# Spatial evictions after the fills of h2, in pairs, and four smaller moves in a two-layer diffusion trunk on eight cores

### What is the reference?

```python
h = rmsnorm(x, norm_pre[l]) * (1 + scale) + shift
# l = 0: attention over all latent and cached keys, plus multi-scale pooling, each times SiLU(its gate)
# l = 1, mixer_c:
u, v, gate = jnp.split(h @ w_in, 3, axis=-1)          # 1024 -> 3 x 1024
u = gelu(u)
v = layernorm(gelu(v), ln_g, ln_b)
sv = einsum('gpq,bnqgc->bnpgc', w_s, v in chunks of 128 positions) + b_s
out = (u * sv * silu(gate)) @ w_out
x = x + gate_l * rmsnorm(out, norm_post[l])
```

### What was edited?

Seven places, no instruction more or less on DVE, ACT, POOL and SP, and the same matmuls on PE:

1. PE, blocks with a successor: `spatial` 0 stands after the third `gate_c`, 1 after the fourth, and 2 to 7 in pairs ahead of the three `u_next`. In the last block the pairs stand after the second, third and fourth `gate_c`.
2. DVE: `mix_c` is cut into `mix_in` (the eviction) and `mix_out` (the product), and these are issued in pairs (`mix_pair`: in, in, out, out). In blocks with a successor all four pairs stand after the fills of h2 and the fourth `gate_u`.
3. PE: the first tile of `out_two` goes over the channel groups k outside and the two column halves inside, and waits for each group by itself (`out_two_first`) instead of for all eight.
4. DVE: `x1_rows` of tile 2 stands ahead of `v_norm` of tile 3, `x1_rows` of tile 3 behind it, and `x1_norm` of tile 1 behind both.
5. ACT and POOL: the square and the root of the layer-0 output of tile 2 (m + 2) stand ahead of the square of x1 of tile 1 and, on POOL, ahead of the root of v of tile 3.
6. DVE, beginning of stage 2: `mix_b(NB - 1)` three rounds later.
7. SP: the first loads of stage 3 eight rounds sooner.

```diff
-                if n == NR - 6:
+                if n == NR - 14:
...
+            def out_two_first(b):
+                g = group()
+                for k in range(8):
+                    pe.wait_ge(s_mt, 8 * b + k + 1)
+                    for nb in range(2):
+                        ins = pe.matmul(GRP[g][:, nb * 512:(nb + 1) * 512], us[:, k, 0:128],
+                                        Wc[:, k, nb * 512:(nb + 1) * 512], start=(k == 0), stop=(k == 7))
+                ins.then_inc(s_w2, 1)
+                freed[GN[g]] = (s_w2f, 4 * b + 1)
...
-                gate_c(b, 0)
-                gate_c(b, 1)
-                spatial(b, 0)
-                gate_c(b, 2)
-                spatial(b, 1)
+                for i in range(3):
+                    gate_c(b, i)
+                    if not more and i >= 1:
+                        spatial(b, 2 * i - 2)
+                        spatial(b, 2 * i - 1)
+                if more:
+                    spatial(b, 0)
                 gate_c(b, 3)
-                spatial(b, 2)
                 if more:
+                    spatial(b, 1)
                     turn_x1(b + 1)
...
                     u_first(b + 1)
...
+                    for i in range(1, 4):
+                        spatial(b, 2 * i)
+                        spatial(b, 2 * i + 1)
+                        u_next(b + 1, i)
...
+                out_two_first(b)
+                for t in range(1, 4):
                     out_two(b, t)
...
-                if r == first_end + 1:
+                if r == first_end + 4:
                     mix_b(NB - 1)
...
+            def mix_pair(b, j):
+                mix_in(b, j)
+                mix_in(b, j + 1)
+                mix_out(b, j)
+                mix_out(b, j + 1)
...
                 if rows:
                     x1_norm(b + 1, 0)
+                    x1_rows(b + 1, 2)
                 v_norm(b, 3)
                 if rows:
+                    x1_rows(b + 1, 3)
                     x1_norm(b + 1, 1)
-                    x1_rows(b + 1, 2)
-                    x1_rows(b + 1, 3)
                     x1_norm(b + 1, 2)
```

More of the change, by code:

```diff
@@ L1035, in out_two @@
                 n = 4 * b + t
-                if t == 0:
-                    pe.wait_ge(s_mt, 8 * b + 8)
                 for nb in range(2):
@@ L1067, in tensor_program @@
                     out_one(b + 1, 3)
-                gate_c(b, 0)
-                gate_c(b, 1)
-                spatial(b, 0)
-                gate_c(b, 2)
-                spatial(b, 1)
+                for i in range(3):
[5 more added lines that the diff above has]
+                    spatial(b, 0)
                 gate_c(b, 3)
-                spatial(b, 2)
                 if more:
+                    spatial(b, 1)
                     turn_x1(b + 1)
-                spatial(b, 3)
-                if more:
                     u_first(b + 1)
[L1080 to L1090, removed]
+                    for i in range(1, 4):
+                        spatial(b, 2 * i)
+                        spatial(b, 2 * i + 1)
+                        u_next(b + 1, i)
+                else:
+                    for j in range(4, 8):
+                        spatial(b, j)
+                out_two_first(b)
+                for t in range(1, 4):
                     out_two(b, t)
@@ L1307, in scalar_program @@
                 if rows:
+                    out_square(m + 2)
                     x1_square(m + 1)
-                    out_square(m + 2)
                     out_square(m + 3)
@@ L1695, in gate_u, with mix_in @@
                                 in1=uT[:, 2 * i:2 * i + 2, :], op=ALU.mult).then_inc(s_us, 1)
-            def mix_c(b, j):
+            def mix_in(b, j):
                 n = 8 * b + j
@@ L1705, in mix_c, with mix_out @@
                                        op0=ALU.mult, op1=ALU.add).then_inc(s_sve, 1)
+            def mix_out(b, j):
+                n = 8 * b + j
                 v.wait_ge(s_sve, n + 1)
@@ L1763, in vector_program @@
                 gate_u(b, 1)
-                mix_c(b, 0)
+                if not more:
+                    mix_pair(b, 0)
                 gate_sg(b, 2)
                 gate_u(b, 2)
-                mix_c(b, 1)
                 if more:
                     even_fill2(b + 1, 0)
+                else:
+                    mix_pair(b, 2)
                 gate_sg(b, 3)
@@ L1773, in vector_program @@
                 gate_u(b, 3)
-                for j in range(2, 8):
-                    mix_c(b, j)
+                for j in range(0 if more else 4, 8, 2):
+                    mix_pair(b, j)
                 for t in range(4):
@@ L1952, in gpsimd_program @@
                     root_one(0, m + 1, s_wq3, s_wr)
-                    root_one(1, m + 1, s_x1q, s_x1r)
+                    root_one(0, m + 2, s_wq3, s_wr)
                 v_root(b, 3)
                 if rows:
-                    root_one(0, m + 2, s_wq3, s_wr)
+                    root_one(1, m + 1, s_x1q, s_x1r)
                     root_one(0, m + 3, s_wq3, s_wr)
```

### What did one profiled run look like?

One profiled execution on the slowest core, in us unless ns is written; L12 is line 12 of the kernel. 1 busy time (PEld: TensorE's weight loads), 2 busy tenths in 40 slices (PEclk: granted clock), 3 DMA queues, 4 the chain that ended last, 5 costly groups with the idle time before them and its releaser, 6 DMA issues.

```text
span 1941.6 us, 36061 instructions; the slowest of 8 cores (1935.4 to 1941.6 us)
## 1 busy us (share of the span) xinstructions
PE 1814.8 (93%) x12721; PEld 922.4 (48%) x12721; DVE 929.9 (48%) x1388; ACT 1021.8 (53%) x1350; POOL 361.0 (19%) x570
## 2 busy tenths in 40 slices
PE   1899999979999999999999989999999999999996
PEld 0544545435555555555555544444444444444442
DVE  7256666532333333211111145566675676766756
ACT  1465556467777777777777743333343333333421
POOL 1134545350000000000000021213122131231210
PEclk9999999999999999999999999999999999999997
DMA  9845443227654344110100050203112032030211
GB/s 254 205 143 140 143 144 120 86 65 185 143 112 104 75 107 116 55 36 13 39 10 7 10 157 1 87 23 109 54 56 87 22 109 87 23 104 18 75 44 44
DMA packets 62001, 165.60 MB, mean 85 GB/s; under 512 B 8706, under 2 KB 26114, under 8 KB 61570
## 3 DMA queue, kind: packets, MB, share of 16 engines
q1 hardware_dynamic: 56546, 149.41, 25.2%
q0 software_dynamic: 5280, 13.90, 5.0%
q10 hardware_dynamic: 2, 0.01, 0.0%
HBM read 131.82 MB, written 45.36 MB: 91 GB/s over the span
## 4 chain that ended last, share of the span: by engine, by line
PE 72%; DVE 9%; issue 6%; POOL 6%; DMA 3%; ACT 2%; DVEq 0%; SPq 0%; POOLq 0%; ACTq 0%
PE ps_D L902 13%; PE ps_B L732 5%; PE ps_A L732 5%; PE ps_C L836 4%; PE ps_A L836 4%; PE ps_B L836 4%; POOL sb_rt L1798 3%; PE ps_D L722 3%; PE ps_A L1040 3%; PE ps_C L846 3%; PE ps_A L846 2%; PE ps_B L846 2%; PE ps_B L1040 2%; PE ps_C L1040 2%; DVE sb_sg L1685 2%
## 5 line engine op out<-in xcount | busy, mean ns | idle before, releaser
L902 PE MATMUL ps_D<-sb_KR,sb_P 128*128 128x129 bf16 x4416 | 302.8, 220 | 0.3 <-ACT sb_P L1096 0.3
L902 PEld LDWEIGHTS ps_D<-sb_KR,sb_P 128*128 128x128 bf16 x4416 | 260.9, 97 | 79.8 <-issue 74.5
L1096 ACT ACTIVATE sb_P<-ps_C 128x1024 bf16<-128x1024 f32 x187 | 190.9, 1021 | 65.4 <-PE ps_C L846 61.2
L1096 ACT ACTIVATE sb_P<-ps_A 128x1024 bf16<-128x1024 f32 x185 | 188.9, 1021 | 66.8 <-PE ps_A L846 65.7
L1096 ACT ACTIVATE sb_P<-ps_B 128x1024 bf16<-128x1024 f32 x180 | 183.7, 1021 | 57.9 <-PE ps_B L846 55.8
L1796 POOL TENSOR_SCALAR sb_rt<-sb_ms 128x1 f32<-128x1 f32 x120 | 48.7, 406 | 886.3 <-ACT sb_sq L1097 765.2
L836 PE MATMUL ps_C<-sb_QA,sb_KT 128*128 128x512 bf16 x374 | 111.5, 380 | 8.5 <-DVE sb_onT L1538 7.4
L836 PE MATMUL ps_A<-sb_QA,sb_KT 128*128 128x512 bf16 x370 | 109.9, 378 | 4.0 <-ACT sb_P L1096 1.8
L1798 POOL TENSOR_TENSOR sb_rt<-sb_rt,sb_mhalf 128x1 f32<-128x1 f32 x160 | 108.5, 678 | 23.7
L732 PE MATMUL ps_A<-sb_hT,sb_W_in 128*128 128x512 bf16 x480 | 108.5, 379 | 0.5 <-ACT sb_W_in L1096 0.5
L836 PE MATMUL ps_B<-sb_QA,sb_KT 128*128 128x512 bf16 x360 | 106.9, 378 | 2.0 <-DVE sb_R L1595 1.1
(11 more groups left out here) (240 smaller groups left out, 3018.2 us busy)
## 6 DMA issues: line engine op xcount, KB each, us to landing
sb_X<-xs SPq DMA_DIRECT2D x32, 512.0 KB, 9.3
sb_adar<-w_adaT SPq DMA_DIRECT2D x32, 512.0 KB, 6.4
sb_Y<-xs SPq DMA_DIRECT2D x32, 512.0 KB, 5.2
ys<-sb_Y SPq DMA_DIRECT2D x32, 512.0 KB, 3.1
sb_adas<-w_adaT SPq DMA_DIRECT2D x16, 512.0 KB, 12.0
sb_Wi<-w_inc POOLq DMA_DIRECT2D x8, 768.0 KB, 9.7
sg_d<-sb_sgA SPq DMA_DIRECT2D x10, 512.0 KB, 5.1
qa_d<-sb_qab SPq DMA_DIRECT2D x10, 512.0 KB, 3.1
```

The costliest lines, as they stand in the source:

```text
L902: ins = pe.matmul(DbO[:, c // 2, c % 2, 0:129], pb[:, half * 512 + c * 128:half * 512 + (c + 1) * 128], KR[:, 2 * d["pair"] + half, 0:129] ...
L1096: return act.activation(out=out, in_=in_, func=func, scale=scale, bias=bias)
```

### How fast was the old version?

| what | us |
|---|---|
| runs shown: lowest, median, highest of 3 | 1964.19, 2026.07, 2113.96 |
| the profiled execution, its own time | 1943.21 |
| its span, slowest core (core 3) | 1941.6 |
| spans of the eight cores | 1935.4 to 1941.6 |
| PE busy in the span | 1814.8 (93%) |
| DVE, ACT, POOL busy | 929.9, 1021.8, 361.0 |
| mean granted clock of PE, core 3 | 0.982 |

### What was predicted before the run?

PE, busy 93% of the span, was taken as the bound, leaving its waits and clock to gain, chiefly in stage 3. 42.8 + 0.4 + 5.5 + 2.2 + 3.6 = 54.5 us off 1943.2 gave 1888.7, range 1872 to 1902.

### Did it help?

The kernel now needs 3.5% less time.

The changed kernel took 1892.5, 1893.5 and 1895.2 us, the kernel before 1961.1 and 1964.2 beside it; the ratio is 0.9649, 95% interval [0.9621, 0.9677]. All ratios in what follows are likewise against executions of the kernel before beside them. Executions in which all cores of a die are slowed for a long time came with most of the kernels here; the comparisons leave them out. Profiled execution against profiled execution the gain is smaller: 1943.2 to 1892.5, 50.7 us, a ratio of 0.974. The forecast was 1888.7, a gain of 54.5. So two things are to be explained: where the 50.7 us come from, and why other executions show nearly 70.

What follows compares the result with a forecast made beforehand.

Steps and rivals of the forecast that it cites:

- The steady block: Stage 3, moves 1 to 5: a block takes 73.85 us against 79.2, 5.35 gained eight times, 42.8 us.
- rival B: Stage 3: DVE stays late (roots), waits reach 3 us, clock falls; 31 us back, 1920; chance 0.12.
- Does that wait cost clock?: Stage 3, u_first's new wait of 1.15 us: no clock loss counted, as block 0's u_first ran in 3.61 us.
- rival A: Stage 3: the 1.15 us wait still costs u_first full clock; 15.2 us back, 1903.9; chance 0.14.
- Rivals B and C: C: stage 3 evictions, all after the fourth gate_u, become the bound; 1973, with the clock 1988; chance 0.04.
- Rival D: Moves 6 and 7: other waits fully replace both; 5.8 us back, 1894.5; counted within the forecast's 0.69.
- Block 0 and the last block: Stage 3's ends: 0.4 us from block 0, about 5.5 us (2 to 7) from the last block.
- Move 7: First product of stage 3: earlier loads remove PE's 2.24 us wait for the mix; 2.2 us gained, between 0 and 2.2.
- Move 6: Start of stage 2: the 7.39 us wait shrinks, two new waits appear; 3.6 us gained, between 0 and 8.9.

### Why was the prediction right, and where it was wrong?

*The steady block* was right in size and shape: 42.8 us predicted, 41.9 measured; waits of 0, 1.15 and 0 us at the second turn, u_first and the pairs, as forecast, and by the forecast's chain of turn, fill and gate_sg. What makes DVE early enough was weighed wrongly. The forecast counted about 2 us for the roots of tile 2, which its rival B calls the weak link, and about 3 for the two mixes; the run without moves 4 and 5 shows them worth 0.95 us a block, the run without moves 1 to 3 shows the mixes between the gate steps worth 2.45. The two overlap: alone, moves 1 to 3 gain 42 - 7.6 = 34 us and moves 4 and 5 gain 42 - 19.6 = 22, together 42. Two slips of the forecast changed no result: the earlier trace rows show no dip of the clock, its loss stands in the earlier trace rows alone; and a group with two spatial products takes PE 3.9 us (1360.76 to 1364.66), where the forecast has 3.7.

*Does that wait cost clock?* It does not, so rival A is out: eight u_first of 3.61 behind two turns and 1.15 us, and in the run without moves 4 and 5 behind 1.70 to 1.96. The Trainium skill, TensorE: Matmul & The Clock Gate, section "Part 4: PE-mode transpose", says that transposes do not count as busy for the clock the way other matmuls do; these rows do not bear out that the turns ahead of the wait cost anything here, as two turns and the wait, 3.1 us in all (1354.21 to 1357.31), left u_first at 3.61. What the forecast took for granted, that a wait of 2.6 us loses the clock, came true in only half of the blocks once the wait at the second turn was gone.

*Rivals B and C* are out: in blocks 1 to 8 u_first waits 1.15 to 1.24 us, and no pair waits. *Rival D* holds for move 7 and not for move 6.

*Block 0 and the last block*: 0.0 for 0.4 and 5.7 for 5.5, by the slices and the earlier mix as described.

*Move 7* was mis-sized: 2.2 was the wait of one core; the mean was 0.9, and undoing it changes no time that shows. That moves 6 and 7 together came near the forecast in the profiled executions (5.8 forecast, 4.5 measured) is partly luck: the one was taken too high and the other too low.

*Move 6* is the step that missed. Its two new waits came as forecast (2.6 for the gate near 430; 0 to 4.1 for the queries, by core), and where the clock holds it is worth 5 us by the stretches (3.6 predicted). But the forecast priced the wait of 7.39 us by the one core of the earlier trace rows, which was back at full clock 3.5 us later (two matmuls in 0.59 at 436.27), and set the higher times aside as a spread ("I predict an execution like the profiled one"). They belonged to this step: in most executions pairs of cores run at 0.81 for about 160 us behind such a wait and lose 22 us. The run with move 6 undone shows it in its trace. For the kernel before itself it is inferred, from the pairs' mean clocks of 0.965 to 0.971 and from the run with move 6 alone, as the profiled execution is one without; the two executions beside the result have no clocks on record, and their times lie among those of the upper group. None of the nine executions of the changed kernel that count here has such a pair. That is the difference between 50.7 us and nearly 70. Over the 20 executions of the kernel before the term was 5 + 14/20 x 22 = 20 us in the mean, and its bound of 8.9 was too low.

### What carries over to other kernels?

When the times of one kernel stand in two groups, price both groups before setting one aside: look at the span and clock of each core, and ask which pause comes ahead of the difference. A wait on the critical engine can cost more than its length and the matmuls right behind it, so the longest waits between dense stretches (here 5.8 us and more) go first, even when something else then waits 2 or 3 us in two places. Two parts of a change that shorten the same chain are not worth their sum; undo each alone before crediting either.

### What did the runs show of the hardware?

After pauses of 5.8 to 7.4 us between dense stretches on all eight cores, PE's granted clock stood at 0.81 for about 160 us on some pairs of cores (0 and 1, 6 and 7), beside cores of the same die at 1.00. In the profiled execution of the kernel before, pauses of the same lengths left all eight cores at 1.00. After 3.1 us, and after waits of up to 4.4 us for the queries, no pair fell, but for the one execution of the kernel before with move 6 alone that stays unexplained. Which pair it takes, and whether one, changed from execution to execution. The Trainium skill, TensorE: Matmul & The Clock Gate, section "Part 1: The HAM clock gate (the "warmup" mystery)", says that dense matmuls on three cores of a die take the whole die to 13/16 of the clock for as long as the load lasts. The level agrees with the 0.81 here. The rest does not: eight cores run dense at 1.00 for most of the kernel, and the low stretch held two cores of four and ended near 600, while PE went on with the same work. What ends it, and what picks the pair, stays open.

A wait of 2.62 us gave u_first 5.30 us in four blocks and 3.61 in four others of the same execution. And a load issued about 2 us sooner, right behind a store instead of after its end, was there no sooner: its slowest part took 10.3 us in place of 6.1 on core 1.
